# Transposed outputs in softmax attention, with probabilities scaled ahead of the transpose, and stick-breaking heads taken in pairs

### Which function is being tuned?

```python
# first block, branches "selected" and "window", on top of the compressed branch o_cmp
o = g0 * o_cmp + g1 * softmax(q @ k1.T * s + bias) @ v1 + g2 * softmax(q @ k2.T * s + bias) @ v2
# first block, stick-breaking heads: weight of key b is exp(log sigmoid(z_b) + sum over later keys of log sigmoid(-z))
# second block (512 tokens are one causal block here):
p_own = jax.nn.softmax(jnp.where(causal, q @ k.T * scale, -jnp.inf), axis=-1)
o = jnp.einsum('bhqk,bhkd->bhqd', p_own, v)
```

### What was edited?

Softmax attention: the probabilities get four buffers (two pairs of two heads). GpSimd multiplies them by the inverse sum and the gate before they are transposed. TensorE transposes a pair one pair later and weighs it two pairs later: now the 64 columns of values are stationary, the transposed probabilities move (512, 384, 256 and 128 columns), and the two heads of a pair alternate, writing partitions 0 to 63 and 64 to 127 of one bank. The branches of `sw` and the compressed branch (through products with the identity) are summed in PSUM. The output comes out transposed; one VectorE copy per unit of pairs takes it (in `sw` its columns reversed). The transposes of these outputs in the mixing stage (`flip`) and in the stage after `ma` go. ScalarE copies 5 and VectorE 3 of a pair's 8 transposed tiles.

Stick-breaking: both heads of a pair are summed, then the next pair's scores are computed, then the pair is weighed with alternating heads.

```diff
-            for b in range(j + 1):
-                mm = nc.tensor.matmul(self.ops[:, 256 * h + HD * j:256 * h + HD * (j + 1)], self.pT[j % 2][:, P * b:P * b + P],
-                                      br.values(b, h, i), start=(b == 0), stop=(b == j))
...
+        probs = [[s.sb(f"probs{i}{h}{tag}", [P, OFF[NT]]) for h in range(2)] for i in range(2)]
...
+                def weigh(p):
...
+                    pe.wait_ge(act_copied, 5 * p + 5)
+                    pe.wait_ge(dve_copied, 3 * p + 3)
...
+                    for b in range(NT):
+                        for h in range(2):
+                            mm = nc.tensor.matmul(ops[64 * h:64 * h + 64, P * b:TOK], branches[k].values(b, h, i), pT[h][:, b, P * b:TOK],
...
+                for p in range(pairs + 2):
+                    q = p - 1
...
+                        turn(q, TURN_ORDER[0:1])
...
+                        turn(q, TURN_ORDER[1:3])
+                    if 0 <= p - 2:
+                        weigh(p - 2)
+                    if p + 1 < pairs:
+                        pe.wait_ge(scores_read, 8 * (p + 1))
+                        scores(p + 1, PAIR_ORDER[:4])
...
+                        turn(q, TURN_ORDER[3:5])
...
+                        turn(q, TURN_ORDER[5:7])
+                    if p + 1 < pairs:
+                        scores(p + 1, PAIR_ORDER[4:])
...
+                        turn(q, TURN_ORDER[7:8])
...
-                    nc.vector.tensor_tensor(to, o, bcast(coef[h][:, :], HD), ALU.mult).then_inc(H.out_read, 1)
-                    nc.vector.tensor_tensor(br.out(h, i), br.out(h, i), tmp[:, :, :], ALU.add).then_inc(added, 1)
...
+            @block.gpsimd
+            def _(pool):
...
+                            pool.tensor_scalar(probs_of(p, h, j), probs_of(p, h, j), coef[p % 2][h][:, j:j + 1],
+                                               gate(h, p // nb)[:, j:j + 1] if gate else C.ones[:, j:j + 1],
+                                               ALU.mult, ALU.mult).then_inc(scaled, 1)
```

```diff
-                for n in range(heads):
-                    if n == heads - 1:
-                        fill(nc, C, ops[1], 3)
-                    sums(n)
-                    if n:
-                        weigh(n - 1)
-                    if n + 2 < heads:
-                        scores(n + 2)
-                weigh(heads - 1)
+                for i in range(heads // 2):
+                    sums(2 * i)
+                    sums(2 * i + 1)
+                    if i + 1 < heads // 2:
+                        scores(2 * i + 2)
+                        scores(2 * i + 3)
+                    weigh(i)
...
+                for i in range(heads // 2):
+                    absolute(2 * i)
+                    plus(2 * i)
+                    absolute(2 * i + 1)
+                    lows(2 * i)
+                    plus(2 * i + 1)
+                    lows(2 * i + 1)
+                    sums_of.add(dve, 4)
+                    if i:
+                        take(i - 1)
+                    sums_of.add(dve, 4)
```

```diff
-                for k in range(4):
-                    for t in range(NT):
-                        mm = nc.tensor.matmul(tps[k][:, P * t:P * t + P], B.oa[:, t, P * k:P * k + P], C.flip[:, :],
-                                              start=True, stop=True)
...
-                for k in range(KD):
+                for k in range(own_heads):
                     for t in range(NT):
                         mm = nc.tensor.transpose(ps[k][:, P * t:P * t + P], cat(t, k), C.ident[:, :])
```

More of the change, by code:

```diff
@@ L1348, in softmax_attention, with __init__ @@
[L1348 to L1361, removed]
+    def __init__(self, keys, values, gate=None):
+        self.keys, self.values, self.gate = keys, values, gate
@@ new lines, with softmax_attention, logits_of, probs_of @@
+TURN_ORDER = [(0, 3), (0, 2), (0, 0), (0, 1), (1, 1), (1, 2), (1, 0), (1, 3)]
+TURN_AT = {(0, 3): (0, 0), (0, 2): (1, 0), (0, 0): (1, 3 * P), (0, 1): (1, 0), (1, 1): (1, 2 * P), (1, 2): (0, 0), (1, 0): (0, 3 * P),
+           (1, 3): (1, 0)}
+TURN_LAST = {(0, 3): 1, (0, 2): 3, (0, 0): 3, (0, 1): 5, (1, 1): 5, (1, 2): 7, (1, 0): 7, (1, 3): 8}
+ACT_COPIES = [(0, 2), (0, 0), (0, 1), (1, 1), (1, 3)]
+DVE_COPIES = [(0, 3), (1, 2), (1, 0)]
+def softmax_attention(nc, C, tag, qT, branches, out, units=4, bias=None, shared_out=None, flipped=False, turned_at=None, ahead=None, after=None):
+    nb = len(branches)
+    pairs = nb * units
+    with Scope(nc) as s:
+        probs = [[s.sb(f"probs{i}{h}{tag}", [P, OFF[NT]]) for h in range(2)] for i in range(2)]
+        if turned_at is None:
+            pT = [s.sb(f"pT{h}{tag}", [P, NT, TOK]) for h in range(2)]
+        else:
+            pT = [nc.alloc_sbuf_tensor_at(f"pT{h}{tag}", [P, NT, TOK], F32, offset=turned_at + 4 * NT * TOK * h) for h in range(2)]
+        low, sums, coef = [[[s.sb(f"{n}{i}{h}{tag}", [P, NT]) for h in range(2)] for i in range(2)] for n in ("low", "sums", "coef")]
+        sps = [s.bank(f"sps{j}{tag}") for j in range(5)]
+        tps = [s.bank(f"tps{j}{tag}") for j in range(2)]
+        ops = s.bank(f"ops{tag}")
+        scores_ready, shared, scores_read, exps, coef_ready, scaled, turned, weighed, out_done = [s.sem(f"{n}{tag}") for n in (
+            "scores_ready", "shared", "scores_read", "exps", "coef_ready", "scaled", "turned", "weighed", "out_done")]
+        act_copied, dve_copied = s.sem(f"act_copied{tag}"), s.sem(f"dve_copied{tag}")
+        def logits_of(h, j):
+            col = PAIR_COL[j](h)
+            return sps[PAIR_BANK[j](h)][:, col:col + P * (j + 1)]
+        def probs_of(p, h, j):
+            return probs[p % 2][h][:, OFF[j]:OFF[j + 1]]
+        def turned_of(h, j):
+            bank, col = TURN_AT[h, j]
+            return tps[bank][:, col:col + P * (j + 1)]
+        def copy(eng, op, p, h, j):
+            eng.wait_ge(turned, 8 * p + TURN_LAST[h, j])
+            eng.wait_ge(weighed, p)
+            return op(pT[h][:, 0:j + 1, P * j:P * j + P], turned_of(h, j).rearrange("p (b n) -> p b n", n=P))
@@ L1369, in _, with scores @@
             def _(pe):
-                H.pe(pe, C, units)
+                def scores(p, order):
+                    i, br = p // nb, branches[p % nb]
+                    for h, j in order:
+                        r = slice(64 * h, 64 * h + 64)
+                        if (h, j) == (1, 1):
+                            pe.wait_ge(shared, p + 1)
+                        mm = nc.tensor.matmul(logits_of(h, j), qT(i)[r, P * j:P * j + P], br.keys(i, h, P * (j + 1))[r, :],
+                                              start=True, stop=True)
+                        if (h, j) == (0, 1):
+                            mm.then_inc(shared, 1)
+                    if order[-1] == PAIR_ORDER[-1]:
+                        mm.then_inc(scores_ready, 1)
@@ new lines, in turn @@
+                def turn(p, tiles):
+                    for h, j in tiles:
+                        pe.wait_ge(scaled, 8 * p + 4 * h + j + 1)
+                        for b in range(j + 1):
+                            mm = nc.tensor.transpose(turned_of(h, j)[:, P * b:P * b + P], probs_of(p, h, j)[:, P * b:P * b + P], C.ident[:, :])
+                        mm.then_inc(turned, 1)
+                def weigh(p):
+                    i, k = p // nb, p % nb
+                    last = k == nb - 1
+                    pe.wait_ge(act_copied, 5 * p + 5)
+                    pe.wait_ge(dve_copied, 3 * p + 3)
+                    if k == 0:
+                        pe.wait_ge(out_done, i)
+                    for b in range(NT):
+                        for h in range(2):
+                            mm = nc.tensor.matmul(ops[64 * h:64 * h + 64, P * b:TOK], branches[k].values(b, h, i), pT[h][:, b, P * b:TOK],
+                                                  start=(k == 0 and b == 0), stop=(last and not shared_out and b == NT - 1),
+                                                  skip_group_check=True)
+                    if last and shared_out:
+                        for j in range(NT):
+                            for h in range(2):
+                                mm = nc.tensor.matmul(ops[64 * h:64 * h + 64, P * j:P * j + P], shared_out(j, h, i), C.ident[:, :],
+                                                      start=False, stop=(j == NT - 1), skip_group_check=True)
+                    mm.then_inc(weighed, 1)
@@ new lines, in _ @@
+                scores(0, PAIR_ORDER)
+                fill(nc, C, ops, 3)
+                for p in range(pairs + 2):
+                    q = p - 1
+                    before = 0 <= q < pairs
+                    if before:
+                        pe.wait_ge(dve_copied, 3 * q)
+                        turn(q, TURN_ORDER[0:1])
+                        pe.wait_ge(act_copied, 5 * q)
+                        turn(q, TURN_ORDER[1:3])
[4 more added lines that the diff above has]
+                        scores(p + 1, PAIR_ORDER[:4])
+                    if before:
```

(176 more changed lines are left out.)

166 lines of the change are left out of this document (30 added, 136 removed).

### What does the profiler show before the change?

The page is one execution under the profiler, slowest core; times in us unless marked ns, Lnnn a source line. Parts: engine busy times, 40 slices in busy tenths (PEclk is TensorE's granted clock), DMA queues, the critical chain, the costliest instruction groups (busy, mean ns, idle before and its releaser), DMA issues. The chain is left out here.

```text
span 1782.2 us, 21660 instructions
## 1 busy us (share of the span) xinstructions
PE 1666.9 (94%) x8246; PEld 1152.6 (65%) x8247; DVE 776.1 (44%) x1339; ACT 501.3 (28%) x821; POOL 190.6 (11%) x250
## 2 busy tenths in 40 slices
PE   6999999999999999999999999999999999999972
PEld 4788887766777877878886788778833333333321
DVE  6345224669676687423335455354621111111114
ACT  4322324555323212222224443252211101111101
POOL 1020000000112122200003000002211011110101
PEclk9999999989999999999999999999899999999996
DMA  9423220025444666422221222128799999999995
GB/s 312 115 71 121 93 95 1 1 90 180 172 149 165 211 240 228 170 72 94 94 94 36 90 75 72 49 98 323 300 392 424 423 424 424 424 424 425 424 417 208
DMA packets 114500, 366.34 MB, mean 206 GB/s; under 512 B 21723, under 2 KB 24967, under 8 KB 89807
## 3 DMA queue, kind: packets, MB, share of 16 engines
q1 hardware_dynamic: 108219, 355.45, 52.4%
q0 software_dynamic: 5760, 9.02, 1.4%
q10 hardware_dynamic: 404, 0.30, 0.1%
HBM read 359.85 MB, written 16.84 MB: 211 GB/s over the span
## 5 line engine op out<-in xcount | busy, mean ns | idle before, releaser
L2505 PE MATMUL x_upa<-x_ring,x_Ta 128*64 128x512 f32 x608 | 135.1, 593 | 12.1 <-DMA x_ring<-in_w_expert_up_dram 12.0
L2505 PE MATMUL x_gpa<-x_ring,x_Ta 128*64 128x512 f32 x608 | 134.1, 592 | 4.8 <-DMA x_ring<-in_w_expert_gate_dram 3.1
L2505 PEld LDWEIGHTS x_upa<-x_ring,x_Ta 128*64 128x64 f32 x608 | 46.6, 137 | 98.0 <-issue 98.0
L2505 PEld LDWEIGHTS x_gpa<-x_ring,x_Ta 128*64 128x64 f32 x608 | 45.7, 137 | 89.5 <-issue 87.7
L374 DVE TENSOR_TENSOR p_lo<-p_raw,p_hi 128x2048 fp32r<-128x2048 f32 (+1 forms) x20 | 44.8, 2238 | 131.7 <-ACT p_hi L687 131.7
L381 PE MATMUL fr_p<-p_hi,u_high 128*128 128x512 f32 x224 | 88.1, 393 | 0.0
L383 PE MATMUL fr_p<-p_hi,u_low 128*128 128x512 f32 x224 | 87.2, 389 | 0.0
L382 PE MATMUL fr_p<-p_lo,u_high 128*128 128x512 f32 x224 | 87.2, 389 | 0.0
L2567 ACT ACTIVATE x_siga<-x_gpa 128x512 f32<-128x512 f32 x19 | 11.3, 597 | 239.8 <-PE x_gpa L2505 239.8
L2530 PE MATMUL x_y0a<-x_ring,x_aTa 128*64 128x512 f32 x304 | 72.9, 600 | 5.2 <-ACT x_aTa L2572 4.5
L2530 PE MATMUL x_y1a<-x_ring,x_aTa 128*64 128x512 f32 x304 | 71.8, 592 | 0.0
(11 more groups left out here) (886 smaller groups left out, 3946.4 us busy)
## 6 DMA issues: line engine op xcount, KB each, us to landing
x_ring<-in_w_expert_up_dram SPq DMA_DIRECT2D x64, 1024.0 KB, 27.8
x_ring<-in_w_expert_down_dram SPq DMA_DIRECT2D x64, 1024.0 KB, 27.3
x_ring<-in_w_expert_gate_dram SPq DMA_DIRECT2D x64, 1024.0 KB, 27.1
p_raw<-in_w_in_dram SPq DMA_DIRECT2D x18, 1024.0 KB, 5.1
adaw0m<-in_w_ada_dram SPq DMA_DIRECT2D x6, 2048.0 KB, 10.2
adaw1m<-in_w_ada_dram SPq DMA_DIRECT2D x6, 2048.0 KB, 9.4
ada_first<-in_ada_w_dram SPq DMA_DIRECT2D x8, 1024.0 KB, 5.2
w_raw0m<-in_mlp_w_dram SPq DMA_DIRECT2D x8, 1024.0 KB, 6.3
```

The source lines that it names most:

```text
L2505: mm = nc.tensor.matmul(ps[CAP * f:CAP * f + CAP, :], self.xT[:, k, CAP * f:CAP * f + CAP], w[m + f][k // 4][:, k % 4, :], start=(k == 0), ...
```

### How long did it take before?

| what | before |
|---|---|
| time, median of 3 | 1781.83 us (1781.66 to 1785.97) |
| the profiled execution's own time / its span | 1783.93 us / 1782.2 us |
| PE busy | 1666.9 us (94%) |
| DVE busy | 776.1 us (44%) |
| ACT busy | 501.3 us (28%) |
| POOL busy | 190.6 us (11%) |
| mean granted TensorE clock | 0.981 |

### What was predicted before the run?

TensorE was taken to bound the attention stages; 25 us from the softmax attentions, about 1 us from removed transposes and zero from stick-breaking gave 1782 - 26 = 1756 us, range 1742 to 1772.

### What happened to the run time?

Faster: a run takes 1.2% less time than it did.

The changed kernel takes 1762.32 us (median of 5, 1757.41 to 1769.82) against 1782.48 us before (median of 5, 1781.66 to 1785.97): 20.2 us less, ratio 0.9884 with a 95% interval of 0.9861 to 0.9906. The profiled execution took 1762.32 us, its span is 1760.5 us.

A forecast was written before the change was run, and what follows sets the result against it.

The forecast's parts named there:

- The main cause: Softmax attentions: TensorE bounds them; with two 64-column products alternating, weighing falls from 5.5 to about 2.2 us a pair.
- what the weighing had cost before: Softmax attentions before the change: weighing 96 blocks costs 26.5 us, 0.28 us each, so 5.5 us a pair.
- 10.9 us for a pair before: Softmax attentions before the change: 65.1 us over three units is 10.9 us a pair, the same pace in `ma`.
- a pace of 7.8 us: Softmax attentions: TensorE needs about 7.2 us a pair, VectorE's circle 7.3 to 8.3 us; 7.8 us a pair taken.
- The shared output: In `sw`: the shared output adds about 0.45 us to TensorE's weighing of about 2.2 us a pair.
- the twelve pairs: Both softmax attentions: with 7.8 us a pair, 12 pairs gain about 37 us, before filling and draining.
- filling and draining: Both softmax attentions: two more pipeline stages cost about 6 us in each, so 25 us of gain remain.
- GpSimd is no bound: Softmax attentions: GpSimd scales 2560 columns a pair in at most 6.5 us, so it fits, but lengthens the drain.
- The way to a slower end: Softmax attentions: GpSimd, sharing memory access with VectorE, takes 11 us or more a pair; kernel about 1800 us; slower 0.05.
- stick-breaking was counted as zero: Stick-breaking: TensorE loses about 2 us of work a pair, but heads no longer overlap; zero gain, plus or minus 4 us.
- the removed transposes: Transposes of the attention outputs taken out: about 1 us gained, as other copies end those waits.
- the start of the weight stream: After `ma`: the experts' weight stream starts there, so the earlier start reaches the kernel's end; no separate size given.

### Why the prediction held, and where its steps missed

The forecast was 1756 us with 1742 to 1772; the kernel takes 1762.3 us.

**The main cause, as forecast.** In the softmax attentions (`sw` in the first block, `ma` in the second) TensorE was and is the bound, and its work per pair fell: in `sw` from 20.0 us busy in 21.6 us for two pairs to 16.5 us in 17.0 us. The forecast said that weighing falls from 5.5 us to 2.2 us a pair, because the values' 64 columns become the stationary operand and two heads' products alternate; after the change it measured 2.2 us. With the two loops exchanged, so that one head follows the other, it is 3.9 us, a pair takes 1.5 us more, the two attentions take 134.6 us (116.0 us as changed, 133.8 us before), and the kernel is back at 0.9976 of the time before (the change as it is: 0.9884). So the alternating is the main cause of the gain; without it the operands exchanged, the deeper pipeline and GpSimd's scaling together bring these two attentions nothing. Whether the alternating would bring as much in the old, shallower pipeline, with VectorE scaling, was not run. That the stationary and the moving operand may be exchanged where the moving one has at most 64 columns, and 2x column tiling then used, is in the Trainium skill, page "TensorEngine Tiling (Array Packing)", section "When to Use Tiling". By the same page, section "Theoretical Speedup", the tiling is worth up to a factor of 2; here it measured 3.9 to 2.2 us, a factor of 1.75.

**Mis-sized: what the weighing had cost before.** The forecast took 10.9 us for a pair before, by a stretch that holds a short first pair (9.0 us) and the last pair's own 2.0 us; steady pairs took 10.8 us, so nothing hangs on that. But it took 5.5 us for a pair's weighing before, 20 blocks of 0.28 us, and so came to 7.2 us of work for TensorE and a pace of 7.8 us. The 0.28 us came from the busy time of one group of these products, which counts the end of every burst although the next group's products already run by then. In the trace of before (timeline: start, length, engine; a block makes two records) seven blocks start at 331.83 us and the scores behind them at 333.54 us, before the last block's record ends:

```profile
331.83 0.88 PE L1293 MATMUL opssw<-kv,pT0sw 128*128 128x64 f32 x6 [0.25 <-ACT pT0sw L1339]
332.55 1.06 PE L1293 MATMUL opssw<-kv,pT1sw 128*128 128x64 f32 x8
333.54 0.48 PE L1274 MATMUL sps4sw<-kwz,qT 64*128 64x256 f32 x1
```

That is 0.24 us a block, and 4.7 us for a pair, so the new order saves 2.5 us of TensorE's work in a pair and not 3.3 us. The scores also cost more: they are now issued in two halves, 1.7 us and 1.1 us, where all in one took 2.4 us. The shared output takes 1.0 us every second pair as forecast, and the transposes did not get dearer (2.7 us a pair, 2.9 us before). In `sw` TensorE is then busy 8.25 us a pair and the pace is 8.5 us; in `ma` it is 8.0 us. At these paces the twelve pairs gain 29.6 us, where 37 us were forecast; less filling and draining they gained 17.8 us, where 25 us were forecast. This is the largest miss.

**Right: filling and draining.** About 6 us an attention were forecast. `sw` takes 75.4 us for 8 pairs of 8.5 us, so 7.4 us are outside the pace, where before it was 88.5 us for 8 of 10.8 us, 2.1 us outside: 5.3 us more. `ma` takes 40.6 us for 4 pairs of 8.0 us, 8.6 us outside, where before it was 45.3 us for 4 of 10.8 us, again 2.1 us: 6.5 us more.

**Right: GpSimd is no bound.** It is busy 9.55 us in 17.0 us; 512 columns with two factors take it 0.77 us, less than the 1.29 us of a two-operand row that bounded the forecast. The way to a slower end, that GpSimd and VectorE hinder each other, did not come: VectorE's 512-wide logits take 685 ns beside GpSimd and took 681 ns before. The Trainium skill, page "GPSIMD Engine Reference", section "Elementwise — side-by-side cycle accounting", gives 769 ns measured for 512 elements of a one-input loop; the trace has 768 ns at most for one of those rows.

**Missed in its own stage: stick-breaking was counted as zero, plus or minus 4 us.** At like clock it is 5.2 us shorter (75.6 against 80.8 us, the latter with only this stage put back as it was). Of these 2.5 us are left behind the mixing stage, which waits for a weight load when stick-breaking ends sooner (131.9 against 134.4 us for both stages); that net lies within the forecast's bounds. That gain is not in the stage's pace: from one pair's sums to the next the changed one takes 17.4 us, and two heads took 17.5 us before. The forecast's reason for no gain, that TensorE's savings do not shorten the pace, since VectorE's sums stand before the next pair, fits: filler products that used up 5.5 us of TensorE's waiting changed nothing. The gain lies at the end. Before, the last head's sum came 8.9 us behind the one before it; now (in the run with the weight loads exchanged, whose clock stayed up) the last two come 3.4 us apart and are weighed together. From the start of the last pair's sums to the copy out is 10.2 us in place of 15.8 us. The forecast looked at the pace and left the tail out.

**Missed: the removed transposes were to give 1 us.** They give nothing where they were taken out, and cost on the side. With two of the mixing stage's weight loads exchanged, so that none is waited for, its first product came 1.6 us sooner (3.0 us behind stick-breaking's last copy out in place of 4.6 us). But TensorE, idle until then, afterwards ran at a clock of 0.50 for some microseconds, as it did in all seven traces without these transposes, and the rest of the stage took 50.7 us in place of 48.9 us: 53.7 us in all, before it was 53.5 us. That the idle time brings the lower clock is argued here; no run puts these transposes back. As the kernel stands the stage takes 55.4 us (56.1 us in a second trace), because one of its weight loads also comes late. That load stands behind another, which the change splits into two halves of 64 partitions, and they run at half rate with the queues full; with stick-breaking put back as it was, and so ending later, the same loads were in time. Windows view (the last three columns are TensorE's clock, the DMA share and GB/s) of the changed kernel, then of the kernel before, with the load over 128 partitions:

```profile
424.00:426.00 2.00, 2.00 (x11) 2.00 (x11) 1.86 (x4) 1.88 (x4) 0.00 (x0) 0.52 1.02 211
428.00:430.00 2.00, 2.00 (x17) 1.96 (x17) 1.89 (x4) 0.74 (x2) 0.00 (x0) 1.00 1.02 207
```

```profile
438.00:440.00 2.00, 2.00 (x17) 1.96 (x17) 1.97 (x5) 0.06 (x1) 0.00 (x0) 1.00 1.01 403
440.00:442.00 2.00, 2.00 (x11) 1.30 (x10) 1.90 (x3) 1.97 (x3) 0.00 (x0) 1.00 1.03 422
```

The Trainium skill, page "SBUF — State Buffer", section "Door 1: The DMA port swizzle", says that partitions 0 to 63 reach only 8 of 16 ports, and 64 to 127 the other 8, with about 218 GB/s as the limit of 8 ports. The trace agrees: 207 and 211 GB/s in these windows and 225 GB/s, a little more, in the one between them, against 403 to 422 GB/s. After `ma`, the first projection waits for VectorE's split all the same (6.3 us behind the last weighing, 6.1 before), and TensorE's idle time where the transposes were is followed by a clock of 0.50 for a few us: 48.9 us to the router in place of 47.3 us, and 47.3 us again with 16 transposes of a constant put back (and once without them, with the heads not alternating, where the clock did not fall).

**Luck.** The misses offset each other in part: against the forecast the softmax attentions gave 7 us less, stick-breaking's own stage 5 us more, and the two stages with the removed transposes 4 to 5 us less, so that the total fell 6 us short of the 26 us. And the two traces differ by 21.7 us in part through the clock at the start of stick-breaking: it was granted at 0.50 there before and at 1.00 in the first trace of the changed kernel, and for the same code up to there at 1.00 in two of five traces and at 0.50 in three. That makes 4.7 us up to the first sum and 3.5 us over the stage (72.1 against 75.6 us). It may be a part of why the changed kernel's runs are spread over 12 us. What decides it in an execution stays open; no run here tells it.

**Right: the start of the weight stream.** The time from the router to the end is 526.2 us before and 527.4 us after (527.2 to 529.7 us in the seven traces of changed kernels), so what was gained up to there reaches the end but for 1 to 3 us.

### What carries over to other kernels?

Where TensorE is the bound and one operand has 64 columns, make that one stationary, let two independent products write the two halves of the output's partitions, and issue them in turn: the order of two loops was worth 19 us here. Read the cost of short products from start to start, since the busy time of a group also counts what overlaps the next group. When an engine's work falls, count the stages behind it anew: the loads and short gaps that the old time had hidden come out, as a wait or as a lower clock. Size a stage by its pace and by its first and last round apart, and look for a gain in the tail when the pace cannot give one.

### What did the runs show of the hardware?

- Two f32 products with 64 stationary columns each, writing partitions 0 to 63 and 64 to 127, start within 10 ns of each other and share the time: 2560 columns in 2.2 us alternating, 3.9 us one head after the other.
- A load into 64 partitions moved 207 to 225 GB/s with the DMA share at 1.02 to 1.05; into 128 partitions 403 to 422 GB/s at 1.01 to 1.03.
- Same code, same place: TensorE's clock was granted at 1.00 in two executions and at 0.50 for about 10 us in three others, after a like idle time of TensorE (1.4 us between the two attentions); a stretch of 9.9 us then took 14.7 us.
